# Seven half-size products in place of eight for 16 of the 22 pairs of the last feed-forward block, and weight sums in units of three pairs

### Which function is being tuned?

```python
D_FF = 256 * ((8 * D_MODEL // 3 + 255) // 256)           # 2816

def swiglu(h, w1, w3, w2):
    return (jax.nn.silu(h @ w1) * (h @ w3)) @ w2

def _half_ffn(h, g, m, k, w1, w3, w2):
    y = swiglu(_modulate(h, g, m, k), w1, w3, w2)        # h is 1024 wide
    return h + (0.5 * m[:, :, 3 * k + 2] * y).astype(h.dtype)
```

### Which lines change?

`GROUPS` of block 3 becomes (6, 8, 8), and `seven(f, g)` is true for every group but the first of every block. So 16 of block 3's pairs are made with seven products of 256 columns; six pairs stay plain. The last block gets tiles of its own for the sums and halves (`th3`, `tl3`, `tf3`, `t1s3`, `ghf256`, `u23_256`), in memory that holds nothing else then. POOL gets the rounds (3,1), behind (2,3), and (3,2), behind the squares of norm 5. `weight_sums` now works through units of three pairs (the last unit of eight pairs has two): for each unit three copies and four accumulations, 7 DMAs, in four steps. A round of six has 14 DMAs instead of 11, and SP waits for a unit at its first pair instead of for the whole round. The third edit serves bookkeeping (`table.get`).

```diff
-GROUPS = ((4, 6, 6, 6),) * 3 + ((7, 7, 8),)
+GROUPS = ((4, 6, 6, 6),) * 3 + ((6, 8, 8),)
 def seven(f, g):
-    return f < 3 and g > 0
+    return g > 0
-SUM_DMAS = 11
-def sums_landed(f, g):
-    return 16 * SUM_DMAS * (SEVEN_ROUNDS.index((f, g)) + 1)
+SUM_DMAS, SUM_PAIRS = 7, 3
+def sum_units(f, g):
+    return [(i, min(SUM_PAIRS, GROUPS[f][g] - i)) for i in range(0, GROUPS[f][g], SUM_PAIRS)]
+def sums_landed(f, g, i):
+    return 16 * SUM_DMAS * (SUM_AT_UNIT[f, g, i] + 1)
...
                     sp.wait_ge(lo_done, PLAIN[t - 2 + q] + 1)
-                    if q == 0:
-                        sp.wait_ge(sum_landed, sums_landed(f, g))
+                if q == 0 and i % SUM_PAIRS == 0:
+                    sp.wait_ge(sum_landed, sums_landed(f, g, i))
...
+        def tokens_of(f):
+            return NLAT if f == 3 else T
+        def product_banks(f):
+            bank = [banks[:, 512 * q:512 * q + tokens_of(f) // 2] for q in range(6)]
+            return {"P6": bank[0], "P5": bank[1], "P3": bank[2], "P7": bank[4], "P1": (bank[5], bank[3])}
+        def sum_tiles(f):
+            return (th3, tl3, tf3, t1s3) if f == 3 else (th, tl, tf, t1s)
...
-                            if f < 3 and ch >= 2:
+                            if ch >= 2:
                                 sums(f, ch - 2)
                                 sums_lo(f, ch - 2)
...
-                        down(d, KC if f == 3 else 0, size, n, segs, None, also)
+                        down(d, 0, size, n, segs, None, also)
...
             def weight_sums(f, g):
-                for at_, out, src in ((3, S[0], tile[1][:, :, 512:D]), (3, S[2], tile[1][:, :, 0:512]), (7, S[1], S[0]),
-                                      (9, S[3], S[1])):
-                    pool.wait_ge(sum_landed, base + 16 * at_)
-                    for i in range(0, n, 3):
-                        pool.dma_start(out[:, i:i + 3], src[:, i:i + 3], accum_op=ALU.add).then_inc(sum_landed, 16)
+                for i, n in sum_units(f, g):
+                    base = 16 * SUM_DMAS * SUM_AT_UNIT[f, g, i]
+                    ...
+                    pool.wait_ge(sum_landed, base + 16 * 3)
+                    pool.dma_start(S[0], tile[1][:, :, 512:D], accum_op=ALU.add).then_inc(sum_landed, 16)
+                    pool.dma_start(S[2], tile[1][:, :, 0:512], accum_op=ALU.add).then_inc(sum_landed, 16)
+                    pool.wait_ge(sum_landed, base + 16 * 5)
+                    pool.dma_start(S[1], S[0], accum_op=ALU.add).then_inc(sum_landed, 16)
+                    pool.wait_ge(sum_landed, base + 16 * 6)
+                    pool.dma_start(S[3], S[1], accum_op=ALU.add).then_inc(sum_landed, 16)
...
             weight_sums(2, 3)
+            weight_sums(3, 1)
             add_squares(4, T)
             cd_pool()
             add_squares(5, NLAT)
+            weight_sums(3, 2)
```

More of the change, by code:

```diff
@@ L169, in mod_places @@
     assert m == 120, m
+    out.append((m, m, {}))
     return out
@@ L787, in seven_products @@
                     pe.wait_ge(t_ready, 5 * (f + 1))
-                product(P5_BANK, W_HI["S1"], W_LO["S1"], *tokens(0, 1)).then_inc(p_done, 1)
+                product(bank["P5"], W_HI["S1"], W_LO["S1"], *tokens(0, 1)).then_inc(p_done, 1)
                 pe.wait_ge(w_lo, w_count(s, "S2"))
-                product(P6_BANK, W_HI["S2"], W_LO["S2"], *sums(0)).then_inc(p_done, 1)
+                product(bank["P6"], W_HI["S2"], W_LO["S2"], *sums(0)).then_inc(p_done, 1)
                 if s:
@@ L1356, in next_mods @@
                 m0, m1, table = MODS[f]
-                for m in table[key]:
+                for m in table.get(key, ()):
                     if m + 2 < m1:
@@ L1408, in hidden_hi @@
                 act.wait_ge(comb_set, comb_count(s, "H"))
-                act.activation(halves(hh[:, i, :]), halves_of(hs), ACT.Copy).then_inc(hf_hi, 1)
+                hs, bh = halves_tiles(f)[2], hidden_bufs(f)[0]
+                act.activation(halves(bh[:, i, :]), halves_of(hs), ACT.Copy).then_inc(hf_hi, 1)
             def seven_act(f, g, i):
@@ L1567, in ffn @@
                     else:
-                        down(d, KC if f == 3 else 0, size, None, ns, also)
+                        down(d, 0, size, None, ns, also)
             def ab_in_act():
@@ L2044, in sums @@
[L2044 removed]
+                ns, (sh, sl, sf, s1) = tokens_of(f), sum_tiles(f)
+                a, b = tmp[2][:, 0:ns], tmp[3][:, 0:ns]
+                dve.tensor_tensor(a, xh[:, k, 0:ns].bitcast(F32), xl[:, k, 0:ns].bitcast(F32), ALU.add)
+                chain(dve.tensor_tensor(b, xh[:, 4 + k, 0:ns].bitcast(F32), xl[:, 4 + k, 0:ns].bitcast(F32), ALU.add))
+                dve.tensor_tensor(thirds(sf[:, 1, :]), half(b, 1), half(a, 1), ALU.subtract)
@@ L2876, in weight_sums @@
             def weight_sums(f, g):
-                r, n = SEVEN_ROUNDS.index((f, g)), GROUPS[f][g]
-                row = 2 * (f * FC + first_chunk(f, g))
-                tile = dr["w13"][row:row + 2 * n].rearrange("(i q) p c -> q p i c", q=2)
-                S = [dr["sums"][r][:, :, q, :] for q in range(4)]
-                base = 16 * SUM_DMAS * r
-                pool.wait_ge(sum_landed, base)
-                pool.dma_start(S[0], tile[1][:, :, 0:512]).then_inc(sum_landed, 16)
-                pool.dma_start(S[1], tile[0][:, :, 0:512]).then_inc(sum_landed, 16)
@@ new lines, in weight_sums @@
+                for i, n in sum_units(f, g):
+                    base = 16 * SUM_DMAS * SUM_AT_UNIT[f, g, i]
+                    tile = dr["w13"][row + 2 * i:row + 2 * (i + n)].rearrange("(i q) p c -> q p i c", q=2)
+                    to = dr["sums"][r][:, i:i + n]
+                    S = [to[:, :, q, :] for q in range(4)]
+                    pool.wait_ge(sum_landed, base)
+                    pool.dma_start(S[0], tile[1][:, :, 0:512]).then_inc(sum_landed, 16)
+                    pool.dma_start(S[1], tile[0][:, :, 0:512]).then_inc(sum_landed, 16)
+                    pool.dma_start(to[:, :, 2:4, :].rearrange("p i b c -> p i (b c)"), tile[0]).then_inc(sum_landed, 16)
+                    pool.wait_ge(sum_landed, base + 16 * 3)
[5 more added lines that the diff above has]
+                    pool.dma_start(S[3], S[1], accum_op=ALU.add).then_inc(sum_landed, 16)
@@ L3072 @@
     dr["out"] = nc.dram_tensor("out_t", (P, KC, NLAT), F32, kind="ExternalOutput").ap()
-    dr["sums"] = nc.dram_tensor("sums", (len(SEVEN_ROUNDS), P, 6, 4, 512), F32, kind="Internal").ap()
+    dr["sums"] = nc.dram_tensor("sums", (len(SEVEN_ROUNDS), P, 8, 4, 512), F32, kind="Internal").ap()
     build(nc, dr)
```

104 lines of the change are left out of this document (54 added, 50 removed).

### What did one profiled run look like?

One profiled execution on the slowest core, in us unless ns is written; L12 is line 12 of the kernel. 1 busy time (PEld: TensorE's weight loads), 2 busy tenths in 40 slices (PEclk: granted clock), 3 DMA queues, 4 the chain that ended last, 5 costly groups with the idle time before them and its releaser, 6 DMA issues.

```text
span 2801.2 us, 38392 instructions
## 1 busy us (share of the span) xinstructions
PE 2693.1 (96%) x15048; PEld 2500.9 (89%) x15048; DVE 1966.3 (70%) x2995; ACT 1136.2 (41%) x1759; POOL 327.6 (12%) x243
## 2 busy tenths in 40 slices
PE   5999999999988999999999999999999989999999
PEld 5999999998986899999999999999997875788887
DVE  7887877784558597877787878787888667643333
ACT  3233232346447634332323424242436857532222
POOL 2101011010012521010101210000021410100000
PEclk8999999999999999999999999999999999999999
DMA  9898989512130047989897485454522110233333
GB/s 374 181 263 235 276 240 264 143 58 67 53 67 1 1 133 213 261 211 292 207 288 185 157 195 171 142 175 126 170 68 83 53 53 1 68 94 101 91 99 104
DMA packets 141633, 417.87 MB, mean 149 GB/s; under 512 B 11664, under 2 KB 12816, under 8 KB 140560
## 3 DMA queue, kind: packets, MB, share of 16 engines
q1 hardware_dynamic: 80544, 235.07, 25.6%
q0 software_dynamic: 43056, 113.25, 18.8%
q10 hardware_dynamic: 17856, 67.12, 7.0%
HBM read 413.29 MB, written 115.34 MB: 189 GB/s over the span
## 4 chain that ended last, share of the span: by engine, by line
PE 77%; DVE 12%; DMA 6%; issue 3%; ACT 2%; POOL 0%; ACTq 0%; SPq 0%; DVEq 0%; POOLq 0%
PE banks L677 10%; PE banks L679 10%; PE banks L681 10%; PE banks L765 7%; PE banks L767 7%; PE banks L766 7%; PE banks L684 5%; PE banks L688 5%; PE banks L686 5%; DMA raw<-sums 3%; DVE banks L1997 2%; DMA mraw<-in_wmn 2%; DVE tmp L2264 1%; PE banks L1210 1%; PE banks L1049 1%
## 5 line engine op out<-in xcount | busy, mean ns | idle before, releaser
L1339 ACT ACTIVATE wh<-raw 128x1024 fp32r<-128x1024 f32 (+3 forms) x230 | 219.9, 957 | 775.1 <-PE banks L681 452.5
L1992 DVE TENSOR_TENSOR wl<-raw,wh 128x1024 fp32r<-128x1024 f32 (+3 forms) x248 | 273.4, 1102 | 169.1 <-ACT wh L1339 168.1
L1997 DVE SCALAR_TENSOR_TENSOR banks<-mraw,scb 128x1024 f32<-128x1024 f32 x240 | 304.6, 1269 | 20.6 <-DMA mraw<-in_wmn 16.9
L677 PE MATMUL banks<-hh,wh 128*128 128x384 f32 x1056 | 270.8, 337 | 10.0 <-DVE wl L1992 9.8
L679 PE MATMUL banks<-hl,wh 128*128 128x384 f32 x1056 | 269.8, 336 | 0.0
L681 PE MATMUL banks<-hh,wl 128*128 128x384 f32 x1056 | 269.8, 336 | 0.0
L677 PE MATMUL banks<-xh,wh 128*128 128x384 f32 x880 | 231.7, 344 | 21.8 <-DVE xl L2256 12.0
L1404 ACT ACTIVATE wh<-raw 128x512 fp32r<-128x512 f32 x162 | 124.5, 774 | 264.8 <-DMA raw<-sums 108.9
L679 PE MATMUL banks<-xl,wh 128*128 128x384 f32 x880 | 225.6, 337 | 0.0
L681 PE MATMUL banks<-xh,wl 128*128 128x384 f32 x880 | 225.4, 337 | 0.0
L765 PE MATMUL banks<-xh,wh 128*128 128x384 f32 x612 | 207.6, 339 | 12.5 <-DVE wl L2062 12.5
(11 more groups left out here) (425 smaller groups left out, 5952.9 us busy)
## 6 DMA issues: line engine op xcount, KB each, us to landing
mraw<-in_wmn ACTq DMA_DIRECT2D x120, 512.0 KB, 5.9
raw<-sums SPq DMA_DIRECT2D x108, 512.0 KB, 5.9
raw<-in_w SPq DMA_DIRECT2D x76, 512.0 KB, 3.6
sums<-in_w POOLq DMA_DIRECT2D x18, 1536.0 KB, 10.2
sums<-in_w POOLq DMA_DIRECT2D x9, 3072.0 KB, 18.5
sums<-in_w POOLq DMA_DIRECT2D x36, 768.0 KB, 9.9
sums<-sums POOLq DMA_DIRECT2D x36, 768.0 KB, 9.5
a<-in_w SPq DMA_DIRECT2D x54, 512.0 KB, 4.6
```

Of the source, the lines that this page charges most:

```text
L677: pe.matmul(bank(h), W, tokens(rh, h), start=(k == 0), stop=False)
L1339: act.activation(wh[slot][:, 0:nk * P], raw[slot][:, 0:nk * P], ACT.Copy).then_inc(hi_done, 1)
L1992: dve.tensor_tensor(wl[slot][:, 0:nk * P], raw[slot][:, 0:nk * P], wh[slot][:, 0:nk * P].bitcast(F32), ALU.subtract).then_inc(lo_done, 1)
L1997: return dve.scalar_tensor_tensor(B67[:], tile, 1.0, scv[:, s, :], ALU.mult, ALU.mult, accum_out=out)
```

### How fast was the old version?

| what | value |
|---|---|
| median of three runs | 2797.39 us |
| profiled execution | 2802.96 us, span 2801.2 us |
| PE busy | 2693.1 us, 96% of the span |
| DVE, ACT, POOL busy | 1966.3, 1136.2, 327.6 us |
| TensorE clock, mean of the span | 0.988 |
| share of the chain that ended last: PE, DVE, DMA | 77%, 12%, 6% |

### What was expected?

PE, busy for 96% of the span, was taken as the bound. 13.4 us saved, less 8.2 for late loads and 2.1 for round (3,1), gave 3.1 us less: 2794 us, own range 2788 to 2800, with rivals 2784 to 2806.

### Faster or slower?

Faster: a run takes 0.54% less time than it did.

The changed kernel takes 2789.44 us (median of 7 executions, 2784.83 to 2790.56), against 2799.54 us for the kernel before in the same comparison (7 executions, 2796.07 to 2810.84). The ratio is 0.9946, with an interval of 0.9927 to 0.9965. In a second comparison, on another occasion, it was 2784.61 to 2797.93 us, 0.9953 (0.9938 to 0.9968). The change is faster by about 0.5%, some 13 to 15 us. I had forecast 2794 us, 3.4 under the median that I had then.

A forecast was written before the change was run, and what follows sets the result against it.

The forecast's parts named there:

- PE bounds, and the matmuls saved: Block 3: PE sets the pace; a pair drops from 10.88 to 10.04 us, saving 13.4 us over 16 pairs.
- DVE, ACT and the room for A12: Block 3 pairs: A12's high half fits by half a microsecond, costed at nothing; 8 us if the room is missing.
- The load of S1 and S2: Block 3, `raw[0]`: PE waits if L exceeds 4.2 us; beside round (3,2) 4.1 pairs are late, 8.2 us lost.
- The rival in which the loads land in time: Block 3: no loss to late loads, so 11.3 us less, 2786 us; chance 0.25.
- the rival with late loads in both groups: Block 3, `raw[0]`: late loads in groups 1 and 2 lose 20 us, making it 9 us slower, 2806 us; chance 0.17.
- Round (3,1) beside block 2: Beside the six seven-product pairs of block 2's group 1: waits of 0.35 us a pair, 2.1 us lost.
- The units: POOL's rounds, 14 DMAs instead of 11: costed at nothing; ends a gain of nothing and three whole DMAs more each round.
- The units' cost on POOL: POOL before the squares of norms 1 and 3, with 41.75 and 21.26 us left: no added time costed.

The follow-up runs named there:

- rounds early: Changed kernel with round (3,2) moved right behind (3,1), beside block 2, ahead of norm 4's squares: 2778.53 us, 0.9937 of the kernel before.
- units only again: Second run of the kernel before with only the units of three pairs added, block 3 as it was: 2790.26 us, ratio 0.9961.
- copies cut: Kernel before with each of a round's three copies done as two DMAs of three pairs: 2798.87 us, ratio 1.0001.
- no rounds: Kernel before without its rounds of sums, loading weights of the same size instead (output not the reference's): 2780.62 us, ratio 0.9938.
- batches crossed: Kernel before with 14 DMAs a round, halves of a group in turn, loads waiting for the whole round: 2796.69 us, ratio 0.9982.
- one in flight: Kernel before with copies cut in two and every DMA of a round waiting for the one before to land: 2792.73 us, ratio 0.9963.
- rounds whole: Changed kernel without its units: rounds in the old order, loads waiting for the whole round: 2797.14 us, 0.9991 of the kernel before.
- units of two: Moved-round kernel (round (3,2) behind (3,1), beside block 2) with units of two pairs instead of three: 2875.52 us, 1.0279 of the kernel before.
- units only: Kernel before with only the units of three pairs added, loads waiting for their own unit, block 3 as it was: 2791.72 us, ratio 0.9974.
- after again: The changed kernel run again, unaltered, as a control: 2784.61 us, 0.9953 of the kernel before.

### Why was the prediction right and where it was wrong?

The measured time lies in my range because the range was wide. The gain is another matter: I forecast 3 us and gave a gain of over 0.2% the smaller chance (0.36), and it is 13 to 15.

**PE bounds, and the matmuls saved: right.** 13.4 us forecast. With no round beside block 3 the rest of the kernel takes 738.5 us instead of 748.8, 10.3 less, but that stretch holds the mixer, whose clock differs from trace to trace. A cleaner cut begins at the squares of norm 5, the last that POOL adds:

```profile
2386.77 1.25 POOL L2896 COPY ssq<-sq 128x512 f32<-128x512 f32 x1 [99.92 <-ACT sq L1479]
```

From there to the end rounds early takes 2776.2 - 2386.8 = 389.4 us, and each of the five kernels with the old block 3 and the same single fall of the clock (units only again, copies cut, no rounds, batches crossed, one in flight) takes 401.5: 12.1 us saved. PE waits 0.75 us longer in it; with that set aside it is 12.8. The pair is 10.06 us, 0.02 over my value, which is 0.3 of what is missing. Some 0.3 us I can't place.

**DVE, ACT and the room for A12: right.** Every pair of group 2 runs at PE's pace, without a wait.

**The load of S1 and S2: right in kind and near in size.** I had L = 6.2 beside the round, 4.1 late pairs and 8.2 us lost; the loads landed in a median of 5.4 us and the first late one in 6.8; five pairs waited in the first profile and three in the second, and group 1 took 10.1 and 8.0 us more. Round (3,2) ran from 2416.0 to 2573, 157 us where I had 152. Without a round L was 3.6 to 3.7 and nothing was lost. The rival in which the loads land in time gave 2786 us, nearer to the measured time than my own forecast, but its mechanism did not happen, nor did that of the rival with late loads in both groups.

**Round (3,1) beside block 2: right.** 2.1 us forecast; 1.9 in the first profile (one wait of 1.58 us at 1742.83) and none in the second.

**The units: this is the step that failed.** I wrote that the next accumulation "follows at about that spacing, waited for or not, so I cost the units at nothing", and gave "a gain of nothing" as the end on the good side. They gave 7 to 11 us, or 12.5 by the difference between rounds whole and the changed kernel. I had looked at what the units cost POOL and not at what POOL's DMAs cost the others. The earlier trace rows had the price of that in them, 12.5 us of waits; without rounds it is 23.9 us in the trace and 18.5 in the medians, and that is the pool from which any gentler form of the rounds can draw. The earlier trace rows even showed a load beside a round at 6.2 us and the earlier trace rows one without at 4.1. From there the question should have been what the change does to the nine rounds running in blocks 0 to 2, and not only to the ones it adds. The sum by measured terms: 12.1 saved, 9.1 lost in group 1, 1.0 in block 2, 9 gained by the units (the middles of two values each), 11.0 us less, or 14.5 with 12.5 for the units, against 13.1 and 15.1 by the ratios, whose intervals reach down to 9.

**The units' cost on POOL: undersized too.** I had let them cost no time. Three rounds took 369 to 385 us instead of 357, 4 to 9 us a round, and the idle time ahead of norm 3's squares was used up. The Trainium skill's rule (DMA: Bandwidth & Descriptors, "Anatomy of one DMA — SWDGE (gpsimd) path"), about 2.0 us fixed for each DMA, gives three more DMAs 6 us a round: for this difference it was a better guide than my nothing. For one DMA it isn't: by it 512 KB take an estimated 3.2 us and 768 KB 3.8, and the medians here, copies and accumulations together, are 6.5 for 512 KB (units of two) and 8.0 for 768 KB (units only).

**A stall costs more than its length.** The step from pair to pair, before against no rounds, splits the 23.9 us. 13.4 are waits. Every late pair also takes 0.25 to 0.30 us more than its wait: the profile counts a wait from the end of a matmul that otherwise overlaps the next (0.34 us long, starts 0.174 apart), which makes 0.17 of it, and the first matmul behind a wait is itself longer (0.44). Ten steps without a fall of the clock hold 3.1 us of this kind. The stretch between blocks 0 and 1 has 1.7. The remaining 5.6, in three steps, are mostly the clock. PE in block 0 before, and the stretch around it:

```profile
492.04 0.45 PE L765 MATMUL banks<-xh,wh 128*128 128x384 f32 x1 [1.88 <-DVE wl L2062]
...
492.83 0.52 PE L765 MATMUL banks<-xh,wh 128*128 128x384 f32 x1
493.15 0.52 PE L766 MATMUL banks<-xl,wh 128*128 128x384 f32 x1
```

```profile
491.22:501.22 10.00, 9.18 (x43) 9.18 (x44) 8.29 (x13) 4.33 (x7) 1.22 (x1) 0.83 1.03 262
```

Matmuls of 384 columns start 0.32 us apart here instead of 0.174. Three waits in blocks 0 and 1 before (1.88, 2.22 and 2.71 us) are followed by such a stretch; these are the three steps, each 1.85 to 1.87 us over its wait. In the changed kernel it is the wait of 2.97 us in group 1, with steps of 0.21 us instead of 0.12, and a granted clock that is the 1.2 GHz level for 3.2 us:

```profile
2533.39:2536.58 3.19, 3.19 (x17) 3.19 (x16) 1.51 (x3) 1.58 (x4) 0.69 (x1) 0.50 0.99 333
```

This was not in my sum. It is why a late load at L = 10.18 is dearer than its wait of 2.22 us: that pair took 18.66 us, 4.05 over 14.61.

### What carries over to other kernels?

Price a background stream of DMAs by what it does to the loads that PE depends on, from the loads' landing times with and without it, and before costing a change of its form at nothing, take it out once and see how much there is to win: here 18.5 us. Try the stream in smaller and slower pieces as far as its deadline allows (here 4 to 8% slower rounds went with 7 to 11 us less), but its engine's own deadlines bound how far it can be slowed (units of two pairs: 78 us slower than before). A deadline is where the bounding engine starts to wait, not where the stream's engine runs out of idle time. Put the stream beside the work whose loads have the longest room (8.1 us of L in block 2, 4.2 in block 3), not beside the work that uses it.

### What did the runs show of the hardware?

- Loads of 512 KB on SP's queue land in a median of 4.2 us without POOL's DMAs and in 7.3 and 7.8 with those of the kernel before, and the modulation loads on ACT's queue in 3.6 and 7.5: about twofold for both, at a DMA share of 0.86 to 0.88.
- POOL's DMAs of 768 KB to 3072 KB went one by one in the kernel before, though the program let several be issued at once. Where copies were cut to 768 and 1536 KB, two of them were in flight together; accumulations of 768 KB never were, in any kernel here.
- A wait of PE costs 0.25 to 0.30 us more than the profile lists for it, in pairs of 384 and of 256 columns.
- The granted clock went to its lower level (1.2 GHz), for some 3 us and once for about 7, around nine of the eleven waits of PE of 1.8 us or more beside or between seven-product pairs (in all profiles but that of units of two). It fell from 1.5 us before PE started again, in the case of 7 us, to 1.5 us behind. Those steps took 1.4 to 1.9 us more than the wait, and 3.0 in the case of 7 us. Waits of 1.91 and 2.14 us there had nothing of the kind behind them, nor had any shorter one. Length alone doesn't decide: in the first product of the mixer behind block 2, after a wait of 1.58 to 1.60 us that every kernel has, the clock fell in three profiles (after again, copies cut, batches crossed) and not in the others. What decides I can't say from them.
- Executions of one kernel differ by 0.7% while such a stream runs and by 0.05% without it.
